# Turned key weights in the last value tile's room; the absorbed x is loaded after their transposes and the x of tile 1 is split earlier (stick-breaking attention layer, 8 cores)

## The edit

The turned key weights of pairs 0 and 1 now lie in the value tile 3 (its later tenants are the weights of the absorbed steps), those of pairs 2 and 3 in the two slots of the q weights of pairs 0 and 1. Their transposes wait for their own split, and for pairs 2 and 3 for unit ("q", 0) alone. The loads of x of blocks 15 to 12 stand behind these transposes in SyncE's queue; blocks 15 and 14 are split at tick -5, block 13 at tick 0, block 12 at tick 1. So the four loads of RAW that go ahead of the transposes of x are now x 13, ("w", 3, 0), x 12 and ("w", 0, 0), and ("w", 3, 1), split at tick 4, is the first load behind them. Blocks 7 to 4 are split at ticks 5, 6 and 7 (before: 8, 9, 11, 12), ("w", 0, 1) at tick 7 (5), ("w", 3, 2) at tick 19 (17). The takes of ("k", 1, 1) and ("bz", 2) lose their shift by -1 tick.

```diff
-LATER = {..., ('k', 3, 1): 1, ('k', 1, 1): -1, ('h', 2): -1, ..., ('k', 1, 2): 1, ('bz', 2): -1, ('v', 0, 0, 0): -1, ...}
+LATER = {..., ('k', 3, 1): 1, ('h', 2): -1, ..., ('k', 1, 2): 1, ('v', 0, 0, 0): -1, ...}
@@ -298,19 +298,16 @@
     -30: [('own', 2), ('own', 3)],
     -25: [('w', 4, 0, None), ('w', 4, 1, None)],
     -20: [('w', 4, 2, None), ('w', 4, 3, None), ('w', 5, 1, None)],
-    -15: [('w', 5, 2, None), ('w', 5, 3, None), ('x', 15, None)],
-    -10: [('x', 14, None), ('x', 13, None)],
-    -5: [('x', 12, None)],
-    0: [('w', 3, 0, None)],
-    1: [('w', 0, 0, None)],
+    -15: [('w', 5, 2, None), ('w', 5, 3, None)],
+    -5: [('x', 15, None), ('x', 14, None)],
+    0: [('x', 13, None), ('w', 3, 0, None)],
+    1: [('x', 12, None), ('w', 0, 0, None)],
     4: [('w', 3, 1, None)],
-    5: [('w', 0, 1, None)],
-    8: [('x', 7, None)],
-    9: [('x', 6, None)],
-    11: [('x', 5, None)],
-    12: [('x', 4, None)],
+    5: [('x', 7, None)],
+    6: [('x', 6, None)],
+    7: [('x', 5, None), ('x', 4, None), ('w', 0, 1, None)],
     14: [('w', 0, 2, None)],
-    17: [('w', 3, 2, None)],
+    19: [('w', 3, 2, None)],
     25: [('w', 3, 3, None)],
     28: [('w', 0, 3, None)],
     31: [('w', 7, 0, None)],
@@ -484,7 +481,9 @@
                                     .rearrange("p (n h t) -> p n h t", n=ABSORBED, t=LATE) for i in range(2))
         xn_hi = k_all[:, 0, :, :, :].rearrange("p i a t -> p (i a t)").rearrange("p (c s d) -> p c s d", s=SUB, c=DCH)
         xn_lo = v_all[:, 0, :, :, :].rearrange("p i s c -> p (i s c)").rearrange("p (c s d) -> p c s d", s=SUB, c=DCH)
-        KT_SLOTS = [KV_SLOTS + pair for pair in range(PAIRS)]
+        kt_hi, kt_lo = ([v_all[:, ABSORBED_TILE, i, 2 * pair:2 * pair + 2, :].rearrange("p s (c d) -> p (s c) d", d=PART)
+                         for pair in range(2)] + [t[:, KV_SLOTS + pair, :, :] for pair in range(2)]
+                        for i, t in enumerate((w_hi, w_lo)))
 
         tri = sb("tri", [PART, PART], F16)
         tri_absorbed = sb("tri_absorbed", [PART, PART], F16)
@@ -703,22 +702,23 @@
                     load(sync, i)
             sync.dma_start(taps[:, :, :], conv_taps_in).then_inc(small_loaded, 16)
             sync.dma_start(future_f32[:, :, :], future_in).then_inc(small_loaded, 16)
-            for i in range(N_FIRST, N_EARLY_LOADS):
+            for i in range(N_FIRST, LOAD["x", NTB - 1, None]):
                 load(sync, i)
             for pair in range(PAIRS):
 
                 sync.wait_ge(split_done, splits_before(w_loads(G_K, pair)))
-                sync.wait_ge(unit_done, UNITS.index(("q", pair // 2)) + 1)
-                for t in (w_hi, w_lo):
-                    sync.dma_start_transpose(t[:, KT_SLOTS[pair], :, :],
-                                             t[:, W_SLOT["w", G_K, pair], :, :].rearrange("p c t -> p (c t)"))\
+                if pair >= 2:
+
+                    sync.wait_ge(unit_done, UNITS.index(("q", 0)) + 1)
+                for kt, t in ((kt_hi, w_hi), (kt_lo, w_lo)):
+                    sync.dma_start_transpose(kt[pair], t[:, W_SLOT["w", G_K, pair], :, :].rearrange("p c t -> p (c t)"))\
                         .then_inc(keys_turned[pair], 16)
             for pair in range(PAIRS):
 
                 sync.wait_ge(keys_turned[pair], 16 * 2)
-            for i in range(N_EARLY_LOADS, N_EARLY_LOADS + RAW):
+            for i in range(LOAD["x", NTB - 1, None], N_EARLY_LOADS + RAW):
                 load(sync, i)
-            sync.wait_ge(split_done, N_EARLY_LOADS)
+            sync.wait_ge(split_done, splits_before(x(*range(SUB * ABSORBED_TILE, NTB))))
             for c in range(0, DCH, 2):
                 for place, t in ((xn_hi, xt_hi), (xn_lo, xt_lo)):
                     sync.dma_start_transpose(place[:, c:c + 2, :, :].rearrange("p c s d -> p (c s) d"),
@@ -853,11 +853,11 @@
                 if pair >= 2:
 
                     pe.wait_ge(kq_low_done, pair - 2 + 1)
-                for i, (a, q) in enumerate(((w_hi, q_hi), (w_hi, q_lo), (w_lo, q_hi))):
+                for i, (a, q) in enumerate(((kt_hi, q_hi), (kt_hi, q_lo), (kt_lo, q_hi))):
                     for c in range(DCH):
                         for parity in range(2):
                             rows_h, first = head_rows(parity), parity * BANK + c * LATE
-                            last = mm(arg[pair % 2][:, first:first + LATE], a[rows_h, KT_SLOTS[pair], c, :],
+                            last = mm(arg[pair % 2][:, first:first + LATE], a[pair][rows_h, c, :],
                                       q[rows_h, pair, OWN - LATE:OWN],
                                       start=(c == 0 and i == 0), stop=(i == 2), skip_group_check=True)
                 last.then_inc(kq_made, 1)
```

More of the change, by code:

```diff
@@ L159 @@
 HALF_PIECES = [3, 9, 2, 0, 5, 6, 1, 8, 8, 24, 4, 6, 20, 19, 12, 5, 4, 11, 4, 6, 6, 5, 4, 16, 7, 10, 3, 16, 6, 7, 6, 10, 0, 10, 2, 9, 2, 5, 7, 10, 2, 7, 2, 6, 1, 11, 0, 1]
-LATER = {('v', 0, 1, 1): 2, ('bz', 1): 1, ('h', 3): -1, ('k', 0, 0): 2, ('bz', 0): 1, ('k', 2, 2): 3, ('v', 0, 1, 0): -1, ('k', 3, 1): 1, ('k', 1, 1): -1, ('h', 2): -1, ('c', 1): -1, ('h', 1): 1, ('o', 0): 2, ('c', 3): -1, ('c', 2): 1, ('o', 1): -2, ('k', 1, 2): 1, ('bz', 2): -1, ('v', 0, 0, 0): -1, ('y', 4): -1, ('y', 6): -1, ('y', 7): -1}
+LATER = {('v', 0, 1, 1): 2, ('bz', 1): 1, ('h', 3): -1, ('k', 0, 0): 2, ('bz', 0): 1, ('k', 2, 2): 3, ('v', 0, 1, 0): -1, ('k', 3, 1): 1, ('h', 2): -1, ('c', 1): -1, ('h', 1): 1, ('o', 0): 2, ('c', 3): -1, ('c', 2): 1, ('o', 1): -2, ('k', 1, 2): 1, ('v', 0, 0, 0): -1, ('y', 4): -1, ('y', 6): -1, ('y', 7): -1}
 POINTS, EARLY_POINTS = 5, 2
```

## The program it belongs to

```python
proj = jnp.einsum('bsd,de->bse', x, w_in)                    # x (1, 2048, 1024), w_in (1024, 4096)
b_c, c_c, h_c, z_c, q, k, v, z_a = jnp.split(proj, 8, axis=-1)
conv_out = silu(z_c) * b_c * causal_conv3(c_c * h_c)
# stick-breaking attention, 8 heads of 64, blocks of 128 queries:
z = q @ k.T / 8
neg_log_keep = where(strict, softplus(z), 0)
after = cumsum(neg_log_keep, reverse=True) - neg_log_keep
w = where(strict, exp(log_sigmoid(z) - after), 0)
attn_out = silu(z_a) * (w @ v)
x = layer_norm(alpha * x + concat(conv_out, attn_out) @ w_out)
```

## Where the time went without the edit

| | |
|---|---|
| time, median of 2 runs | 324.62 us (323.91 to 325.33) |
| the profiled execution | 322.38 us, span of its slowest core 320.7 us |
| TensorE busy | 307.1 us, 96% of the span |
| VectorE, ScalarE, GpSimd busy | 218.7, 190.4, 50.7 us |
| TensorE busy from 60 to 90 us | 30.0 of 30 us |
| TensorE busy from 90 to 100 us | 7.57 of 10 us |
| granted TensorE clock, 20 to 40 us and 50 to 80 us | 0.81 and 1.00 |

### Profiler output for the unedited kernel

How to read it: one execution, slowest core, us unless ns; L and a number is a source line. 1 busy time by engine, 2 the same in 40 slices (tenths; PEclk the granted TensorE clock), 3 DMA queues, 4 the chain that set the end, 5 groups by cost and what they waited for, 6 DMA issues and landing times.

```text
span 320.7 us, 7529 instructions; the slowest of 8 cores (317.0 to 320.7 us)
## 1 busy us (share of the span) xinstructions
PE 307.1 (96%) x3254; PEld 207.8 (65%) x3254; DVE 218.7 (68%) x345; ACT 190.4 (59%) x263; POOL 50.7 (16%) x49
## 2 busy tenths in 40 slices
PE   8999999999988999989999999999999999999991
PEld 3787585566573575678874787575876577874440
DVE  2756577655479865662767876697769897877076
ACT  4755554553288665743755788866677667566221
POOL 2000000010111110202111120232221312322203
PEclk9988889999899999999999999998999999999998
DMA  5999959699728102142243424042214251000003
GB/s 141 282 322 307 326 149 168 160 211 199 258 71 256 68 2 69 65 115 85 67 134 97 145 90 133 0 133 65 67 67 131 68 134 67 0 2 2 0 0 132
DMA packets 29313, 38.40 MB, mean 120 GB/s; under 512 B 18528, under 2 KB 20576, under 8 KB 29280
## 3 DMA queue, kind: packets, MB, share of 16 engines
q1 hardware_dynamic: 28992, 37.66, 42.6%
q10 hardware_dynamic: 288, 0.26, 0.2%
HBM read 32.68 MB, written 1.05 MB: 105 GB/s over the span
## 4 chain that ended last, share of the span: by engine, by line
PE 83%; DVE 10%; ACT 2%; DMA 2%; issue 2%; SPq 0%; DVEq 0%; ACTq 0%
PE proj L840 56%; PE arg L929 4%; PE arg L879 4%; PE arg L840 4%; PE o_acc L975 3%; PE arg L903 3%; PE proj L834 2%; PE arg L1026 2%; PE sums L915 2%; DMA k_all<-in_w_blocks_dram 2%; DVE xt_lo L1241 2%; DVE sp L1316 2%; DVE w_lo L1241 1%; PE o_acc L954 1%; DVE sp L1279 1%
## 5 line engine op out<-in xcount | busy, mean ns | idle before, releaser
L1509 POOL TENSOR_TENSOR parts<-wt,parts 128x640 f16<-128x640 f32 (+7 forms) x20 | 35.4, 1768 | 134.3 <-ACT parts L1144 134.3
L840 PE MATMUL proj<-xo_hi,w_hi 128*128 128x256 f16 (+1 forms) x192 | 54.3, 283 | 0.9 <-DVE v_all L1251 0.9
L840 PE MATMUL proj<-xo_hi,w_lo 128*128 128x256 f16 (+1 forms) x192 | 54.2, 282 | 0.0
L840 PE MATMUL proj<-xo_lo,w_hi 128*128 128x256 f16 (+1 forms) x192 | 54.2, 282 | 0.0
L840 PE MATMUL proj<-w_hi,xt_hi 128*128 128x256 f16 x160 | 45.0, 281 | 0.8 <-DVE w_lo L1241 0.7
L840 PE MATMUL proj<-w_hi,xt_lo 128*128 128x256 f16 x160 | 44.9, 280 | 0.0
L840 PE MATMUL proj<-w_lo,xt_hi 128*128 128x256 f16 x160 | 44.9, 280 | 0.0
L1241 DVE SCALAR_TENSOR_TENSOR w_lo<-raw,w_hi 128x1024 f16<-128x1024 f32 (+2 forms) x34 | 37.2, 1096 | 9.8 <-ACT w_hi L1056 9.6
L840 PE MATMUL proj<-xt_hi,w_hi 128*128 128x512 f16 x96 | 37.2, 388 | 1.6 <-DVE xt_lo L1241 1.6
L1126 ACT ACTIVATE parts<-sp 128x640 f16<-128x640 f32 (+11 forms) x24 | 19.4, 808 | 31.1 <-DVE sp L1316 26.2
L840 PE MATMUL proj<-xt_lo,w_hi 128*128 128x512 f16 x96 | 37.2, 387 | 0.0
(11 more groups left out here) (155 smaller groups left out, 576.3 us busy)
## 6 DMA issues: line engine op xcount, KB each, us to landing
raw<-in_w_blocks_dram SPq DMA_DIRECT2D x23, 512.0 KB, 4.5
raw<-in_x_blocks_dram SPq DMA_DIRECT2D x8, 512.0 KB, 3.8
raw<-in_w_out_dram SPq DMA_DIRECT2D x8, 512.0 KB, 3.7
k_all<-in_w_blocks_dram SPq DMA_DIRECT2D x3, 512.0 KB, 12.8
v_all<-in_w_blocks_dram SPq DMA_DIRECT2D x2, 512.0 KB, 14.4
k_all<-in_x_blocks_dram SPq DMA_DIRECT2D x2, 512.0 KB, 14.2
v_all<-in_x_blocks_dram SPq DMA_DIRECT2D x2, 512.0 KB, 13.9
raw<-in_x_own_rows_dram SPq DMA_DIRECT2D x2, 512.0 KB, 3.5
```

The source lines that it names most:

```text
L840: last = mm(bank_of(u)[:, cols], lhs, rhs, start=start, stop=stop, skip_group_check=True)
L1509: nc.gpsimd.tensor_tensor(lo, seen(wt[:, :], n), hi, ALU.subtract).then_inc(wtl_done, 1)
```

## Timing with the edit

The edit cost 6.3% of the run time.

The changed kernel took 342.81 us (median of 11 runs, 341.84 to 345.04) beside 323.1 us for the kernel before in the same session: ratio 1.063, 95% interval 1.0595 to 1.0664. It is slower by 19.7 us, where 335.0 us and at most 340.0 us had been predicted. The profiled execution has a span of 340.2 us (320.7 us before). (The two medians alone give 1.061, within the interval.)

A forecast was written before the change was run, and what follows sets the result against it. TensorE, busy 96% of the span, was taken as the bound. Terms 12 + 3 - 2.4 gave +12.6 us; with some small later waits possibly vanishing, 335.0 us was expected from 324.6 us, range 330.0 to 340.0.

The forecast's parts named there:

- the scores of step 0 start about 3 us later: Start of tile 1's chain: splits of late x 15 and x 14 precede the absorbed queries' evictions, delaying step 0's scores 3 us.
- What can be won are two waits of 1.6 and 0.8 us: TensorE near 92 us: waits for late splits of x of tile 1, claimed as all the change can win.
- The key transposes end 4 us sooner, near 54.2 us: SyncE's queue: four transposes of 1.34 us each behind the third pair's split (47 us) end near 54.2, not 58.20 us.
- x 15 and x 14 land near 58 and 59.5 us: Loads issued only after the key transposes; their splits precede the absorbed queries' evictions on ScalarE and VectorE, costing 3 us.
- The load of ("w", 3, 1) comes behind the transposes of x: Tick 4: ScalarE awaits this load, moving step 1's exponential from 80.43 to about 94.5 us; step 3's scores 12 us late.
- Unit ("bz", 1) waits 3 us more: VectorE clamps step 3, then splits x 5, x 4 and ("w", 0, 1), 3.6 us, before this unit goes on: 3 us more.
- 2.4 us are given back: The two TensorE waits near 92 us, 1.6 and 0.8 us, disappear and are subtracted from the loss.
- The sum is 12 + 3 - 2.4 = 12.6 us: Whole kernel: delay of step 3's scores plus unit ("bz", 1)'s wait, less the waits won, gives +12.6 us.
- some of the small later waits may vanish: An unsized allowance stated beside the sum of +12.6 us: small waits later in the kernel might disappear.
- The way to the other side: Transposes of x start by 75 us, go faster without loads; ("w", 3, 1) lands by 84 us; kernel ends near 323 us.

## Afterwards

### Why the kernel is slower, and where the prediction fell short

The main cause, shown: the loads of x of blocks 15 to 12 were put behind the key transposes in SyncE's queue, and their splits late. With these four loads and their ticks put back, and all else of the change left in, the kernel took 1.0053 times the time before, against 1.063 for the change: 5.8 of 6.3 points, some 18 of the 19.7 us. It acts through three things in a row. Their sizes are differences of ratios with intervals of 0.7 to 0.9 points to either side, and these runs were made on other chips than the change:

1. The splits of x 15 and x 14 stand ahead of the evictions of the absorbed queries. The change had them land so late that they ran at 60.07 and 62.40 us, and TensorE waited 6.1 us. With the two loads alone issued ahead of the key transposes the ratio was 1.044, 1.9 points less.
2. The transposes of x stand behind the split of block 12 and ahead of the load of ("w", 3, 1), for which ScalarE then stood 9.2 us with the exponential of step 1 behind it. With that load and the next issued ahead of the transposes of x the ratio was 1.050, 1.3 points less; with both edits 1.033, 3.0 points less, so within the noise the two add.
3. The late turning itself. With both edits 3.3 points are left, and with the four blocks of x back 0.5. The 2.8 points between, some 9 us, are read from the trace as the price of x 7, which is split only when x is turned, and of the loads that wait for its room.

The prediction had the direction and the chain of causes right and the size wrong: 335.0 us was 7.8 us too low. The step that failed is its size for the first delay: "the scores of step 0 start about 3 us later" was 8.0 us, because x 15 and x 14 landed up to 2.9 us later than put down and because TensorE then ran at half its clock, for which the sum had no term. This error went into every later step. Step by step:

- What can be won are two waits of 1.6 and 0.8 us: right. They vanished in the change, and with the new ticks of tile 1 alone too, where one of 3.2 us took their place (ratio 1.0063).
- The key transposes end 4 us sooner, near 54.2 us: nearly right. The last landed at 54.95 us, and the loads behind them were issued from 55.1 us, 3.1 us sooner than before. The new rooms alone were worth nothing, 0.9998.
- x 15 and x 14 land near 58 and 59.5 us, and the scores of step 0 start 3 us later: right in its mechanism, and the term that was mis-sized. With six loads issued within 4 us the two landed at 60.07 and 62.38 us, and the scores of step 0 started at 71.5 instead of 63.5 us, 8.0 us late. The landing is 2.9 us of the missing 5.0 (x 14). Nearly all the rest is the clock: after the 6.1 us wait TensorE was granted 0.50 for 4 us, and the last absorbed queries and 12 matmuls of a unit, which took 0.88 and 2.70 us before, took 1.47 and 4.01 us, 1.9 us more.
- The load of ("w", 3, 1) comes behind the transposes of x and holds back the exponential of step 1 to 94.5 us: right in its mechanism; it came at 100.49 us. Block 12 was ready at 83.2 instead of 78.5 us, which is the error of the step before, the eight transposes took 10.9 us (10.6 in the sum), and the load landed 5.4 us after its issue where 4 had been taken. The scores of step 3 started 18.9 us late (101.10 against 82.16 us), not 12; and at a clock of 0.77 they took 6.9 us, 5.7 us before (at 0.92), another 1.2 us without a term.
- Unit ("bz", 1) waits 3 us more: right, 2.9 us.
- 2.4 us are given back: right. With 18.9, 1.2 and 2.9 us lost and the wait of 0.8 us won, the scores of step 4 started 22.3 us late (114.84 against 92.54 us); with the wait of 1.6 us won as well the first "y" unit was 20.5 us late (125.2 against 104.7 us). The span is 19.5 us longer.
- The sum is 12 + 3 - 2.4 = 12.6 us, which from 324.6 us gives 337.2 us; the forecast was 335.0. The 2.2 us between have no term but that "some of the small later waits may vanish". They did not: the two small waits behind those were 0.9 and 0.4 us before, and 0.9 and 0.7 us in the changed kernel.
- The way to the other side, transposes of x that start by 75 us and ("w", 3, 1) landed by 84 us, did not come about: they started at 83.2 us and it landed at 99.5 us.

So the 7.8 us are 7.1 us by which the sum was short of the measured 19.7 us, and the 2.2 us taken off it, less 1.5 us because the time before came out at 323.1 instead of 324.6 us. The sum had no wrong sign and no missing wait in the chain; a wait of 2.0 us for the late split of x 13 that it did not name was hidden behind the larger one for ("w", 3, 1). It took the landing times of loads too short, and each wait of TensorE as if the next matmuls ran at full clock.

What was not settled: how the 2.8 points of the late turning divide between the split of x 7 and the room of ("w", 0, 1), as the traces show both in one chain and no run here parts them; how much of the 5.8 points is the place of the four loads and how much their later ticks; and what the change costs on the chips of the experiments.

### What to carry to other kernels

A queue that issues in order, feeding engines that work in order, makes every load's place in it a dependence: before a load is moved behind something slow (eight transposes, 11 us), look up the first tick at which any later load of the queue is split, and what stands behind that split. Making room for a transpose to go sooner is worth nothing if nothing waits for it (0.9998 here), and putting it ahead of loads that something does wait for, and splitting these late, cost 5.8 points here. Size such a delay with the landing time of loads issued together, and add the slow clock behind each long wait of TensorE.

### What the runs showed of the hardware

- Loads of 512 KB that are issued together land much later than others. The 23 loads of weights into `raw` of the changed kernel have a median of 4.2 us. Of the six that were issued within 4 us, from 54 to 66 us (issue, KB each, median us to landing):

```profile
k_all<-in_x_blocks_dram SPq DMA_DIRECT2D x2, 512.0 KB, 5.9
raw<-in_x_blocks_dram SPq DMA_DIRECT2D x2, 512.0 KB, 9.3
raw<-in_w_blocks_dram SPq DMA_DIRECT2D x2, 512.0 KB, 10.1
```

  From 60 to 66 us the DMA engines were busy at 1.01 and moved 296 GB/s. The Trainium skill, "DMA: Bandwidth & Descriptors", Queues, rings and completion order, says that each engine takes its descriptors in the order of the ring; that the two issued first took 5.9 us and the four behind them 9.3 and 10.1 us agrees.
- A wait of 6.1 us was followed by 4 us at 1.2 GHz (granted 0.50), which cost 1.9 us. One of 7.5 us was followed by scores of step 3 that took 6.9 us (mean clock 0.77) instead of 5.7 us (0.92), and in the kernel with only x 15 and x 14 issued early one of 8.3 us by scores that took 8.2 us (0.65), where two other kernels on that chip took 5.4 us. So a long wait of TensorE cost 1.2 to 2.8 us beyond itself.
- A transpose held SyncE's queue for 1.33 us when no load ran beside it (seven of the eight of x in the changed kernel took 1.33 to 1.35 us), but the first two of the key weights, from 26.04 us on among the early loads, took 9.7 and 3.5 us:

```profile
26.04 9.72 SPq L714 DMA_TRANSPOSE v_all<-w_hi  x1
35.80 3.46 SPq L714 DMA_TRANSPOSE v_all<-w_lo  x1
```
